# Feed-forward up projections of a two-layer encoder step: seven block products for eight (Strassen's scheme), in exact float32 splits

## The chip, the cores and the metric

The kernel runs on one core of one Trainium2 chip. The metric is the device time of one execution in microseconds. Names: PE is TensorE (matmuls), PEld its weight loads, DVE is VectorE, ACT is ScalarE, POOL is GpSimd, SP is SyncE (which here issues the weight loads).

## The reference, cut to what matters

The kernel evaluates two consecutive encoder layers for two request groups that share the weights: 512 frames of a new stream and 8 x 16 frames of running streams, T = 640 tokens, d_model = 1024. Each layer has a token mixer, a memory cross-attention and a SwiGLU feed-forward, each with an RMS norm in front and a residual add behind. Only the feed-forward and the end of the cross-attention matter here:

```
def swiglu(h, w1, w3, w2):                 # h = rmsnorm(x) * gain, (640, 1024) float32
    return (jax.nn.silu(h @ w1) * (h @ w3)) @ w2     # w1, w3: (1024, 2816), w2: (2816, 1024)
x = x + cross_attn(...)                    # ends with o @ wo, wo: (512, 1024)
x = x + swiglu(rmsnorm(x, g), w1, w3, w2)
```

## The kernel before, in words

Activations lie transposed: `x` (in the trace `resid`) is 128 partitions x 8 rows of 128 features x 640 tokens. Weights stream from HBM through `ring`, four slots of 128 x 2048 elements, loaded by SyncE in the order of use. A product in float32 is made from three products of a coarser type (F32R): each operand is split into a high part (ScalarE copies it into the type) and a low part (VectorE or GpSimd subtracts the high part from the value), and TensorE adds high x high, high x low and low x high in PSUM (`split_product`; `mm` is L798). High parts come from `high_part` and `high_row` (ACT, L1494), low parts from `low_part` (L2033) and `low_row` (L2025). Weight parts lie in `w_split`, rows in `h_split`, gated rows in `g_split`. T is cut into two halves of 320 columns (HT), since a PSUM bank holds 512.

The end of the cross-attention (`wo`): 8 output tiles of 128 features. For each, TensorE does 24 matmuls of 320 columns into one of two PSUM buffers (G), VectorE adds the tile to `x` (`add_residual`, L1997), ScalarE and VectorE split the row for the feed-forward (`ffn_rows`), ScalarE squares it and VectorE sums the squares (L2015, L2018) for the norm. The norm's factor per token is applied after the products, its gain in the split of the rows. GpSimd splits the last two weight chunks of `wo` here (`output_low`, L710).

The feed-forward of a layer goes in two halves of 11 hidden tiles each (HALF). A unit is one hidden tile: two products (w1 and w3) of 8 x 3 x 2 matmuls into the two buffers of G. VectorE takes the first out times the norm factor (L2401), ScalarE applies Silu, VectorE multiplies by the second (L2410), by the factor (L2412), and splits the result into high (L2414) and low (L2416). Meanwhile ScalarE and VectorE split the next unit's two weight pieces of 128 x 1024. After 11 units come 8 down tiles (K = 11 x 128, in two pieces of 6 and 5), each added to `x` (L2444). All of it is in loops on the engines (`Fori`). Each engine follows its own written order, and semaphores tie them: an up piece may be split when the product that read its slot is done, a PSUM buffer is written again when its reader has passed. GpSimd does nothing in the feed-forward but a memset.

## Time and profile before

| | us |
|---|---|
| median of 3 runs | 1813.92 (1813.88 to 1814.5) |
| profiled execution, span from the first to the last instruction | 1812.1 |
| what the median has beside this span | 1.8 |
| PE busy | 1766.3 (97%) |
| DVE busy | 888.0 (49%) |
| ACT busy | 510.9 (28%) |
| POOL busy | 159.2 (9%) |
| feed-forward of layer 0, one piece of PE's work in the chain of waits | 464.64 |
| feed-forward of layer 1, likewise | 457.62 |

An engine's busy time is the time in which it had an instruction under way. The chain of waits follows the execution back from its last instruction, each time to what released it. The profiled execution is one run; its span stands in the second line, and the profile gives no other time of its own.

### The profile page before, as it was taken

The page shows a single profiled execution, that of the slowest core. Times are in us where ns is not written, and L with a number is a line of the kernel's source. Part 1 is how long each engine was busy: PE and PEld are TensorE (multiplying, and loading weights), DVE is VectorE, ACT ScalarE, POOL GpSimd, SP SyncE. Part 2 cuts the span into 40 slices and gives each one's busy share as a digit, 9 for nine tenths or more (in the row PEclk, how much of TensorE's full clock was granted, in tenths as well). Part 3 has the DMA queues.
Part 4 walks back from the last instruction along what each step waited for, and adds up shares of the span by engine and source line. Part 5 has one row for each costly group of instructions (what it writes and reads, how often), then busy time and mean ns, then how long its engine had stood idle before and what let it go on. Part 6 is the DMA issues. An engine that isn't in the chain of part 4 may idle for free.

```text
span 1812.1 us, 27654 instructions
## 1 busy us (share of the span) xinstructions
PE 1766.3 (97%) x11792; PEld 1608.6 (89%) x11792; DVE 888.0 (49%) x1398; ACT 510.9 (28%) x791; POOL 159.2 (9%) x153
## 2 busy tenths in 40 slices
PE   7999998999999999999999999899999999999997
PEld 6566556988999999999999997699799999999997
DVE  3699857557544323444335135644764442244431
ACT  4111254354322111122232144533442111111211
POOL 3011101221000000000023132100110000000000
PEclk9999999999999999999999998999999999999999
DMA  7222420251311122221223224213232112222120
GB/s 252 99 78 92 112 100 7 105 205 64 116 69 55 64 101 71 76 72 48 94 94 49 93 70 177 99 48 140 94 124 85 62 48 87 93 70 82 51 91 31
DMA packets 32059, 161.61 MB, mean 89 GB/s; under 512 B 8600, under 2 KB 9240, under 8 KB 18032
## 3 DMA queue, kind: packets, MB, share of 16 engines
q1 hardware_dynamic: 24032, 121.97, 20.1%
q0 software_dynamic: 7952, 38.60, 6.0%
q8 instruction: 52, 0.85, 0.2%
q14 instruction: 23, 0.19, 0.0%
HBM read 149.87 MB, written 10.42 MB: 88 GB/s over the span
## 4 chain that ended last, share of the span: by engine, by line
PE 93%; DVE 3%; ACT 1%; issue 1%; DMA 0%; POOL 0%; SPq 0%; DVEq 0%; ACTq 0%
PE G L798 88%; PE S L798 2%; PE Q L798 2%; PE Q L1408 1%; ACT work L1494 1%; ACT rstd L1494 0%; DMA ring<-in_w_mk 0%; DVE ev_low L2267 0%; DVE stats L2297 0%; PE Q L1205 0%; DVE stats L2563 0%; DVE work L2310 0%; DVE rstd L2018 0%; ACT mkT L1494 0%; ACT front L1494 0%
## 5 line engine op out<-in xcount | busy, mean ns | idle before, releaser
L798 PE MATMUL G<-h_split,w_split 128*128 128x320 f32 x5184 | 763.6, 309 | 0.0
L798 PEld LDWEIGHTS G<-h_split,w_split 128*128 128x128 f32 x5184 | 760.6, 188 | 0.2 <-issue 0.2
L1494 ACT ACTIVATE w_split<-ring 128x1024 fp32r<-128x1024 f32 (+2 forms) x172 | 165.0, 961 | 750.0 <-PE G L798 750.0
L798 PE MATMUL G<-g_split,w_split 128*128 128x320 f32 x2112 | 310.4, 309 | 0.0
L798 PEld LDWEIGHTS G<-g_split,w_split 128*128 128x128 f32 x2112 | 309.9, 188 | 0.0
L798 PE MATMUL G<-front,ring 128*128 128x128 f32 (+2 forms) x832 | 222.2, 428 | 11.2 <-DMA ring<-in_w_mk 9.4
L2033 DVE TENSOR_TENSOR w_split<-ring,w_split 128x1024 fp32r<-128x1024 f32 (+2 forms) x154 | 166.8, 1084 | 132.4 <-ACT w_split L1494 132.1
L798 PEld LDWEIGHTS G<-front,ring 128*128 128x128 f32 x832 | 132.2, 192 | 99.8 <-issue 96.0
L2410 DVE TENSOR_TENSOR work<-work,G 128x640 f32<-128x640 f32 x44 | 36.1, 821 | 204.1 <-PE G L798 204.1
L2108 DVE SCALAR_TENSOR_TENSOR front<-front,par 128x512 f32<-128x512 f32 x240 | 113.6, 547 | 0.1
L2401 DVE TENSOR_TENSOR work<-G,rstd 128x640 f32<-128x640 f32 x44 | 36.3, 824 | 128.7 <-PE G L798 116.2
L2444 DVE TENSOR_TENSOR resid<-resid,G 128x640 f32<-128x640 f32 x32 | 26.3, 821 | 84.2 <-PE G L798 84.2
L1494 ACT ACTIVATE front<-G 128x640 f32<-128x640 f32 (+3 forms) x44 | 24.4, 573 | 143.8 <-PE G L798 143.8
L798 PE MATMUL G<-front_r,ring_split 128*128 128x320 f32 x384 | 57.3, 310 | 0.0
L798 PEld LDWEIGHTS G<-front_r,ring_split 128*128 128x128 f32 x384 | 56.4, 188 | 0.0
L727 POOL TENSOR_TENSOR w_split<-ring,w_split 128x1024 fp32r<-128x1024 f32 x18 | 43.5, 2415 | 119.2 <-ACT w_split L1494 119.2
L1997 DVE TENSOR_TENSOR resid<-resid,G 128x640 f32<-128x640 f32 x31 | 25.3, 816 | 54.3 <-PE G L798 54.3
L636 POOL DMA_DIRECT2D o_y<-resid x8 | 4.3, 543 | 477.8 <-DVE resid L2444 477.8
L731 POOL DMA_DIRECT2D front<-in_sc_state x4 | 3.6, 900 | 480.7 <-PE G L798 480.7
L1494 ACT ACTIVATE h_split<-resid,par 128x640 fp32r<-128x640 f32 x32 | 26.5, 828 | 46.8 <-DVE resid L1997 45.8
L2416 DVE TENSOR_TENSOR g_split<-work,g_split 128x640 f32 (+1 forms) x44 | 36.3, 826 | 5.0
L2412 DVE TENSOR_TENSOR work<-work,rstd 128x640 f32<-128x640 f32 x44 | 36.3, 824 | 1.5
(310 smaller groups left out, 1765.2 us busy)
## 6 DMA issues: line engine op xcount, KB each, us to landing
ring<-in_w_up0a SPq DMA_DIRECT2D x11, 1024.0 KB, 4.9
ring<-in_w_up0b SPq DMA_DIRECT2D x11, 1024.0 KB, 4.9
ring<-in_w_up1a SPq DMA_DIRECT2D x11, 1024.0 KB, 4.9
ring<-in_w_up1b SPq DMA_DIRECT2D x11, 1024.0 KB, 4.8
front<-in_mem_k POOLq DMA_DIRECT2D x8, 1024.0 KB, 7.2
front<-in_mem_v POOLq DMA_DIRECT2D x8, 1024.0 KB, 11.4
ring<-in_w_down0a SPq DMA_DIRECT2D x8, 704.0 KB, 4.0
ring<-in_w_down0b SPq DMA_DIRECT2D x8, 704.0 KB, 4.1
```

Of the source, the lines that this page charges most:

```text
L727: nc.gpsimd.tensor_tensor(lo, src, hi.bitcast(F32), ALU.subtract).then_inc(split, 1)
L798: return nc.tensor.matmul(out, lhsT, rhs, start=start, stop=stop, **kw)
L1408: m = nc.tensor.transpose(Q[0:z - a, e, a:a + P], fP[it % 2][:, e, a:z], ident)
L1494: return nc.scalar.activation(*a, **k)
L1997: v.tensor_tensor(x[:, j, :], x[:, j, :], src, ALU.add)\
L2033: v.tensor_tensor(lo, src, hi.bitcast(F32), ALU.subtract).then_inc(split, 1)
L2108: ins = v.scalar_tensor_tensor(out=out, in0=src, scalar=tap, in1=out, op0=ALU.mult, op1=ALU.add)
L2401: v.tensor_tensor(tmp[:, j % 2, :], GF[n % 2], ffn_std, ALU.mult).then_inc(read[n % 2], 1)
L2410: v.tensor_tensor(raw, raw, GF[(n + 1) % 2], ALU.mult).then_inc(dve_self, 1)
L2412: v.tensor_tensor(raw, raw, ffn_std, ALU.mult).then_inc(dve_self, 1)
L2416: v.tensor_tensor(lo, raw, hi.bitcast(F32), ALU.subtract).then_inc(read[(n + 1) % 2], 1)
L2444: v.tensor_tensor(x[:, j, :], x[:, j, :], GF[n % 2], ALU.add).then_inc(read[n % 2], 1)
```

## The change

The up projection of one hidden tile is seen as a 2 x 2 block product: the contraction of 1024 in two halves of 4 rows of 128, the tokens in two halves of 320, and the two output columns of blocks are the w1 and the w3 tile. The eight block products become seven (Strassen's scheme in Winograd's form): seven operands from the weights (three blocks as they are and four differences or sums, `SUMS`) times seven from the rows. A product is 4 x 3 matmuls of 320 columns into one PSUM bank. Each operand is still split in high and low: ScalarE the high part (`operand_high`), VectorE the low one (`operand_low`). GpSimd makes the four weight sums of each unit (`weight_sum`) and, at the end of the cross-attention, the row sums (`row_difference`, `row_sums`). The four outputs (C11, C12, C21, C22) are put together from four banks by ScalarE copies, VectorE adds and one GpSimd subtraction (`up_steps`, `ffn_sums`). The weight operands have four slots, in the room of `w_split`.

The hidden tiles go in five passes of 5, 5, 4, 4, 4 units with 8 down tiles after each, so that there are 40 residual adds a layer for 16. The banks of S and Q are used in turn with those of G. The `wo` tiles come in the order 0, 4, 1, 5, 2, 6, 3, 7. The loops are unrolled.

```diff
+PASSES = (5, 5, 4, 4, 4)
+WO = (0, 4, 1, 5, 2, 6, 3, 7)
+UP = (("a11", 0, 0, 0, True), ("diff", 3, "b12-b22", 1, True), ("a", 1, 1, 0, False),
+      ("sums", 6, "b22-b12+b11", 1, False), ("sums", 5, "b12-b11", 2, True),
+      ("a", 2, "b21-b22+b12-b11", 3, True), ("sums", 4, 3, 2, False))
...
 TensorE
+                def up_product(f, i):
+                    kind, row, _, bank, start = UP[i]
+                    u = l * KH + f
+                    pe.wait_ge(op_low, PRODUCTS * u + i + 1)
+                    if start:
+                        bank_wait(("up", f), bank)
+                    elif i < 6:
+                        pe.wait_ge(copied, 2 * u + bank + 1)
+                    else:
+                        pe.wait_ge(c22_read, u + 1)
...
+                    for k in range(4):
+                        if f == 0:
+                            pe.wait_ge(row_low, row_count(l, kind, k))
+                        for wpart, xpart in ((0, 0), (0, 1), (1, 0)):
+                            m = mm(out, w7[:, slot, wpart, k, :], rows7[:, row, xpart, k, :],
...
+                    down_part(p, 0, range(n - 1))
+                    down_part(p, 1, range(1))
+                    down_part(p, 0, range(n - 1, n))
+                    down_part(p, 1, range(1, n))
...
 GpSimd
+            def row_sums(l, k):
+                s4, s1, s2 = (raw7[:, o, 1, k, :] for o in (4, 5, 6))
...
+                nc.gpsimd.tensor_tensor(s1, s1, s2, ALU.add).then_inc(row_sum, 1)
...
+                nc.gpsimd.tensor_tensor(s2, s2, diffs[k], ALU.add).then_inc(row_sum, 1)
...
+                nc.gpsimd.tensor_tensor(s4, s4, s2, ALU.subtract).then_inc(row_sum, 1)
+            def weight_sum(l, f, n):
...
+                if f:
+                    pool.wait_ge(op_low, PRODUCTS * (u - 1) + (2, 5, 4, 6)[n])
...
+                nc.gpsimd.tensor_tensor(wsum[n], a, b, ALU.subtract).then_inc(sum_ready, 1)
+            def ffn_sums(l):
+                for f in range(KH):
+                    if f + 1 < KH and f + 1 not in PASS0:
+                        weight_sums(l, f + 1)
+                    u, b = l * KH + f, f % 2
+                    pool.wait_ge(u3_ready, u + 1)
+                    pool.wait_ge(copied, 2 * u + 2)
+                    nc.gpsimd.tensor_tensor(cc[b][:, 0:HT], raw[b][:, HT:T], cc[b][:, 0:HT], ALU.subtract)\
+                        .then_inc(u2_ready, 1)
+                    if f + 1 in PASS0:
+                        weight_sums(l, f + 1)
...
 ScalarE, one unit
+                    act.wait_ge(up_done, PRODUCTS * u + 1)
...
+                    A(first_part, banks[0], ACT.Copy).then_inc(copied, 1)
+                    up_high(f, 4)
...
+                    A(cc[b][:, 0:HT], banks[1], ACT.Copy).then_inc(copied, 1)
...
+                    up_high(f, 5)
...
+                    up_high(f, 6)
+                    act.wait_ge(c11_read, u + 1)
+                    A(raw[b][:, 0:HT], raw[b][:, 0:HT], ACT.Silu).then_inc(silu, 1)
+                    up_high(f, 7)
+                    up_high(f, 8)
+                    up_high(f, 9)
+                    act.wait_ge(c21_scaled, u + 1)
+                    A(raw[b][:, HT:T], raw[b][:, HT:T], ACT.Silu).then_inc(silu, 1)
+                    up_high(f, 10)
+                for p, n in enumerate(PASSES):
+                    for f in range(PASS0[p], PASS0[p] + n):
+                        up_steps(f)
+                    down_high(l, p, 0)
+                    down_high(l, p, 1)
+                    gate_high(f)
...
 VectorE, one unit
+                    up_low(f, 4)
+                    if f == 0:
+                        rows_low("sums", 3)
+                    up_low(f, 5)
...
+                    v.tensor_tensor(raw[b][:, left], banks[0], std[:, left], ALU.mult).then_inc(c11_read, 1)
+                    if f > PASS0[pass_of(f)]:
+                        gate_low(f - 1)
+                    up_low(f, 6)
...
+                    v.tensor_tensor(raw[b][:, right], banks[1], first_part, ALU.add).then_inc(u3_ready, 1)
+                    up_low(f, 7)
...
+                    v.tensor_tensor(cc[b][:, right], banks[2], raw[b][:, right], ALU.add).then_inc(c22_read, 1)
+                    up_low(f, 8)
...
+                    v.tensor_tensor(cc[b][:, right], cc[b][:, right], std[:, right], ALU.mult)
...
+                    v.tensor_tensor(raw[b][:, left], raw[b][:, left], std[:, left], ALU.mult)
...
+                    v.tensor_tensor(raw[b][:, right], banks[3], raw[b][:, right], ALU.add).then_inc(c21_read, 1)
...
+                    v.tensor_tensor(raw[b][:, right], raw[b][:, right], std[:, right], ALU.mult).then_inc(c21_scaled, 1)
+                    up_low(f, 9)
...
+                    v.tensor_tensor(cc[b][:, left], banks[2], cc[b][:, left], ALU.add).then_inc(c12_read, 1)
...
+                    v.tensor_tensor(raw[b], raw[b], cc[b], ALU.mult).then_inc(g_raw, 1)
+                    up_low(f, 10)
+                for p, n in enumerate(PASSES):
+                    for f in range(PASS0[p], PASS0[p] + n):
+                        up_steps(f)
+                    down_low(p, 0)
+                    down_low(p, 1)
+                    gate_low(f)
```

`up_high(f, i)` and `up_low(f, i)` split operand i of unit f, those from 7 on being the next unit's; operand i + 4 may be split when product i is done. `gate_high` and `gate_low` split the gated tile of the unit before.

## Rows read from the trace of the kernel before

**Rows 1.** The page: span, busy time by engine, PE and its clock in 40 slices.
```profile
span 1812.1 us, 27654 instructions
PE 1766.3 (97%) x11792; PEld 1608.6 (89%) x11792; DVE 888.0 (49%) x1398; ACT 510.9 (28%) x791; POOL 159.2 (9%) x153
PEclk9999999999999999999999998999999999999999
```
**Rows 2.** Chain of waits in order of time: start us, length us, what.
```profile
467.78 464.64 PE G L798 x3168
...
1345.06 457.62 PE G L798 x3120
1802.70 0.83 DVE resid L2444
```
**Rows 3.** Groups by line and shape, whole span: busy us, mean ns; idle before, releaser.
```profile
L2018 DVE TENSOR_TENSOR rstd<-rstd,work 128x640 f32<-128x640 f32 x23 | 18.8, 819 | 1.3 <-ACT work L1494 0.9
L2217 DVE TENSOR_TENSOR front<-front,toks 128x512 f32<-128x512 f32 x5 | 3.5, 692 | 0.2
L2018 DVE TENSOR_TENSOR rstd<-rstd,work 128x256 f32<-128x256 f32 x5 | 2.1, 425 | 0.9 <-ACT work L1494 0.5
L1494 ACT ACTIVATE w_split<-ring 128x640 fp32r<-128x640 f32 x32 | 23.7, 742 | 119.3 <-PE G L798 119.3
L1494 ACT ACTIVATE front<-G 128x512 f32<-128x512 f32 x10 | 6.0, 596 | 52.0 <-PE G L798 52.0
L1494 ACT ACTIVATE mkT<-G 128x256 f32<-128x256 f32 x8 | 3.1, 383 | 17.3 <-PE G L798 17.3
```
**Rows 4.** VectorE in order of time, the starts of two units of the old loop.
```profile
503.02 0.82 DVE L2410 TENSOR_TENSOR work<-work,G 128x640 f32<-128x640 f32 x1 [4.72 <-PE G L798]
...
517.10 0.82 DVE L2410 TENSOR_TENSOR work<-work,G 128x640 f32<-128x640 f32 x1 [4.72 <-PE G L798]
```
**Rows 5.** VectorE and GpSimd in order of time, 310 to 323: start, length from first to last.
```profile
310.97 5.81 POOL L690 TENSOR_TENSOR ring_split<-ring,ev_weights 128x1024 fp32r<-128x1024 f32 x2 [14.38 <-ACT ev_weights L1494]
311.57 7.36 DVE L2267 TENSOR_TENSOR ev_low<-front,ev_high 128x640 fp32r<-128x640 f32 x4
...
319.59 3.02 DVE L2267 TENSOR_TENSOR ev_low<-front,ev_high 128x640 fp32r<-128x640 f32 x4
```
**Rows 6.** The same view, 438 to 446, in the wo stage of layer 0.
```profile
438.54 0.88 DVE L2025 SCALAR_TENSOR_TENSOR h_split<-resid,par,h_split 128x640 fp32r<-128x640 f32 x1 [0.90 <-ACT h_split L1494]
...
439.53 5.34 POOL L710 TENSOR_TENSOR ring_split<-ring,ring_split 128x1024 fp32r<-128x1024 f32 x2 [39.80 <-ACT ring_split L1494]
...
441.05 1.56 DVE L2025 SCALAR_TENSOR_TENSOR h_split<-resid,par,h_split 128x640 fp32r<-128x640 f32 x1 [0.90 <-ACT h_split L1494]
...
442.54 0.81 DVE L1997 TENSOR_TENSOR resid<-resid,G 128x640 f32<-128x640 f32 x1
443.27 2.29 DVE L2015 TENSOR_TENSOR rstd<-work 128x640 f32<-128x640 f32 x1
```
**Rows 7.** GpSimd alone, in order of time: one of 256 elements, one of 1024.
```profile
29.18 0.72 POOL L654 TENSOR_TENSOR mkT<-mkT,rstd 128x256 f32<-128x256 f32 x1 [0.93 <-ACT rstd L1494]
...
964.60 2.41 POOL L727 TENSOR_TENSOR w_split<-ring,w_split 128x1024 fp32r<-128x1024 f32 x1 [5.28 <-ACT w_split L1494]
```
**Rows 8.** The wo stage of layer 0: in order of time, and busy us by engine in windows.
```profile
433.01 26.65 PE L798 MATMUL G<-front_r,ring_split 128*128 128x320 f32 x180
436.81 0.82 DVE L1997 TENSOR_TENSOR resid<-resid,G 128x640 f32<-128x640 f32 x1 [2.26 <-PE G L798]
...
433.00:467.80 34.80, 34.80 (x237) 34.32 (x236) 24.00 (x33) 15.59 (x20) 5.70 (x3) 1.00 0.42 152
```
**Rows 9.** Windows: length; busy PE, PEld, DVE, ACT, POOL (count); clock, DMA, GB/s.
```profile
296.00:320.00 24.00, 21.77 (x97) 12.64 (x96) 20.02 (x17) 11.53 (x17) 6.36 (x3) 1.00 0.03 12
...
1112.00:1118.00 6.00, 2.65 (x19) 2.21 (x18) 5.49 (x8) 2.87 (x9) 2.82 (x6) 0.78 1.01 371
```

More of the change, by code:

```diff
@@ L133, in _pairs, with _pieces, pass_of @@
 def _pairs(tile):
-    return lambda i: TILE0[tile] + 2 * i + 2
+    return lambda i: ("tile", TILE0[tile] + 2 * i + 2)
+def _pieces(name, n=2):
+    p = PIECE0[name]
+    return lambda i: ("split", p + n * (i + 1))
+PRODUCTS = 7
+PASS0 = [sum(PASSES[:p]) for p in range(len(PASSES))]
+TURNS = []
+for _p, _n in enumerate(PASSES):
+    TURNS += [("up", PASS0[_p] + _f) for _f in range(_n)] + [("down", _p)]
+TURN = {turn: t for t, turn in enumerate(TURNS)}
+DOWNS = KD * len(PASSES)
+def pass_of(f):
+    return max(p for p in range(len(PASSES)) if PASS0[p] <= f)
 def _cross_ffn(l):
@@ L546, in piece @@
         def piece(name, u, s):
[L548 to L554 removed]
+            slot = (CHUNK[name] + u) % RING
@@ new lines, in piece @@
+            if name[0] == "d":
+                n = PASSES[int(name[-1])]
+                return (ring[:, slot, 0:n * P],) + tuple(ws[:, s, part, 0:n * P] for part in range(2))
+            w = ring[:, slot, :].rearrange("p (k n) -> p k n", k=KD)
+            src = w[:, :, s * P:(s + 1) * P]
+            parts = [split_weights(name, s, part).rearrange("p (k n) -> p k n", k=KD) for part in range(2)]
+            return src, parts[0], parts[1]
+        ROWS7 = {"a11": slice(0, 1), "a": slice(1, 3), "diff": slice(3, 4), "sums": slice(4, 7)}
@@ new lines, in build, with row_count @@
+        ROW_ORDER = [(kind, k - (kind == "sums")) for k in range(5) for kind in ("a11", "sums", "diff", "a")
+                     if (kind == "sums" and k) or (kind != "sums" and k < 4)]
+        ROW_AT = {row: i + 1 for i, row in enumerate(ROW_ORDER)}
+        def row_count(l, kind, k):
+            return len(ROW_ORDER) * l + ROW_AT[kind, k]
+        UP = (("a11", 0, 0, 0, True), ("diff", 3, "b12-b22", 1, True), ("a", 1, 1, 0, False),
+              ("sums", 6, "b22-b12+b11", 1, False), ("sums", 5, "b12-b11", 2, True),
+              ("a", 2, "b21-b22+b12-b11", 3, True), ("sums", 4, 3, 2, False))
@@ new lines, in cross_and_ffn @@
+                for j in range(KD):
+                    r, k = WO[j], WO[j] % 4
+                    if j % 2:
+                        rows_high("diff", k)
+                    read_wait(act, TILE0[f"wo{l}"] + j)
+                    A(raw7[:, 4:7:2 if j % 2 else 1, 1, k, :][:, 0:2], halves(x[:, r, :]), ACT.Copy,
+                      scale=pr(f"ffn{l}", r)).then_inc(row_part, 1)
+                    if j % 2:
+                        rows_high("a", k)
+                    else:
+                        rows_high("a11", k)
+                        if k:
+                            rows_high("sums", k - 1)
+                    square(x[:, r, :])
+                    if j == 0:
+                        output_high(2)
+                        output_high(3)
+                    if j >= 4:
+                        operand_high(l, 0, j - 4)
@@ L1838, in cross_and_ffn @@
+                for p, n in enumerate(PASSES):
+                    for f in range(PASS0[p], PASS0[p] + n):
+                        up_steps(f)
+                    down_high(l, p, 0)
+                    down_high(l, p, 1)
+                    gate_high(f)
+                    last = p == len(PASSES) - 1
+                    if last and l == 0:
                         log_exp_table()
                     for j in range(KD):
-                        nxt = (down, j + 1) if j < KD - 1 else (f"up{l}b" if half == "a" else "cgu", 0)
@@ L1841, in cross_and_ffn @@
-                        if j < KD - 1 or half == "a" or l == 0:
-                            high_part(*nxt, 0, half_used, KD * (2 * l + (half == "b")) + j + 1)
-                            high_part(*nxt, 1, tile_done, TILE0[down] + j + 1)
-                        if l == 0 and half == "b":
-                            read_wait(act, TILE0[down] + j)
+                        if j < KD - 2:
+                            down_high(l, p, j + 2)
+                        elif not last:
+                            for i in range(2):
+                                operand_high(l, f + 1, 2 * (j - KD + 2) + i)
+                        elif l == 0:
+                            high_part("cgu", 0, j - KD + 2, down_done, DOWNS * (l + 1) - KD + j + 1)
@@ L1846, in cross_and_ffn @@
+                        if last and l == 0:
+                            act.wait_ge(down_read, DOWNS * (l + 1) - KD + j + 1)
                             high_row(hs, j, "mix1")
```

485 lines of the change are left out of this document (313 added, 172 removed).

## The prediction

> **What bounds the kernel now.** The page comes first: TensorE is busy 97% of the span, VectorE 49%, GpSimd 9%, and the clock is full nearly throughout [rows 1]. The chain of waits says where the few idle stretches are. The feed-forward of each layer is one piece without a gap: 464.64 us for 3168 matmuls in layer 0 and nearly the same in layer 1 [rows 2]. That is 0.1467 us a matmul, and no split, gate or residual add shows in it, neither inside a half nor at the change from up to down. So a removed matmul is worth 0.147 us for as long as the other engines stay hidden. The question is how much of their cover is left. For that I read the durations by shape, then one unit of the old loop, then the places where VectorE and GpSimd work at once.
>
> **What is removed.** A hidden tile of 128 took 2 products x 8 x 3 x 2 = 96 matmuls of 320 columns, 14.08 us; the two starts in [rows 4] are 14.08 apart too. Seven products x 4 x 3 = 84 take 12.32 us (1.76 each). 44 units lose 528 matmuls: **-77.4 us**. The down matmuls stay as many (5 + 5 + 4 + 4 + 4 tiles of K against 11 + 11), the weight bytes too.
>
> **Prices of the new small operations.** VectorE: 640 elements 0.82 us, 512 0.69, 256 0.42 [rows 3], so 320 about 0.49 (between 256 and 640). Back to back, the next starts before the one before has ended: four of 640 take 3.02 [rows 5], so each holds the engine 0.73; likewise 0.60 (512) and 0.40 (320). ScalarE: 640 0.74, 512 0.60, 256 0.38 [rows 3], so about 0.45 for 320. GpSimd: 256 elements 0.72, 1024 2.41 [rows 7], so on the line between them 512 takes 1.28 and 320 takes 0.86.
>
> Per unit VectorE now has seven weight lows of 512, eight operations of 320 and two of 640: 8.9 us by pitch, 10.4 by whole durations. ScalarE has seven highs, four of 320, one of 640: 6.7 us. GpSimd has four weight sums of 512 and one of 320: 6.0 us. Each alone fits under 12.32.
>
> **Together they don't fit so easily.** GpSimd starts two operations of 1024 at 310.97, VectorE four of 640 at 311.57: these take 7.36 us where four like them take 3.02 a little later, and GpSimd's two take 5.81 for 2 x 2.41 [rows 5]. 2 x 2.41 + 4 x 0.73 = 7.75, and both end 7.96 after the start: they took turns. Again at 439.53: VectorE's 0.88 and 0.82 become 1.56 and 2.29, but the residual add between them, whose one input is PSUM, keeps its 0.81 [rows 6]. So operations with both inputs in SBUF exclude GpSimd's; those with one in PSUM don't. The second GpSimd operation held VectorE off from 442.61 to 444.87, 2.26 us: some 0.15 of each start is hidden. Of the 17 VectorE operations in a unit twelve are of the first kind, 6.9 us by pitch; with GpSimd's 6.0 that is 12.9 for a unit of 12.32.
>
> I lay one inner unit out, with turns where both ask. From the start of low 4: low 4 0 to 0.69, low 5 to 1.29; sum 1 to 2.42 (the first C11 step beside it); gate low to 3.09; sum 2 to 4.22; low 6 to 4.75; sum 3 to 5.88 (U3 beside it); low 7 to 6.41; the GpSimd difference to 7.12 (C22 beside it); low 8 7.65, scale 8.07; sum 0 to 9.20; scale 9.53, C21 9.95, scale 10.47, low 9 11.0, C12 11.47, product 12.32, low 10; next low 4 at **12.83**. With the five GpSimd starts not hidden it is 13.6; I take 13.1, as several steps arrive within 0.1 us of their ScalarE partner. TensorE feels it through product 6, which waits for the read of C22. In the first unit of a pass that read is done at 9.35 and product 6 is due at 10.56: 1.2 us in hand. Only loops with sums for a following unit are long: two in a pass of four, three in a pass of five; the last is at 12.32. Stall: 2 x 0.78 - 1.2 = 0.4 (three passes) and 3 x 0.78 - 1.2 = 1.1 (two), 3.4 a layer, **+7 us**. Bounds: 12.83 gives 1 us, 13.6 gives 18.
>
> **Change from up to down.** Before, the next down piece was split under the last up product and there were two changes a layer; now there are five, and down pieces 0 and 1 lie in the slots that the last products read. ScalarE's order puts the second Silu ahead of down high 0, VectorE's puts C12 and the gate product ahead of down low 0. From C22's read in the last unit: last product ends 2.3; C12 to 2.84; product (waits for it) to 3.7; low 0 (512 or 640) to 4.32 or 4.45. TensorE, done at 2.3, starts down at about 4.4: 2.1 us, ten times, **+21 us**. Lower bound 0 (the old change cost nothing [rows 2]), upper 4 each, if gate low and low 1 were late too: by the order, the first down part has n-1 tiles of K (2.6 to 3.5 us) to cover them. From down to up nothing is lost: operands 0 and 1 are split while down 7 runs (3.5 us), 2 and 3 under products 0 and 1 (3.5 us) by about 2.0. VectorE in the downs has an add and a low for every 3.5 to 4.4 us: hidden. 24 more residual adds a layer lie there.
>
> **Rows at the end of the cross-attention.** In the wo stage the seven operand rows are made. From the first residual add at 436.81 to the end of wo at 459.66 [rows 8] come 22.8 us, then products 0 to 2 and the statistic (5.3 + 1.1), and row k = 3 of product 3 is due 1.3 later, at about 467.3. Two-SBUF work of VectorE in this time: four a11 and four diff lows of 320 (3.2), four of 640 (3.2), three sums of 960 (3.2), seven squares (5.1), four weight lows (2.4): 17.1 us, against 24.0 busy in all now [rows 8]. GpSimd: two lows of 1024 that it has now [rows 6], 16 of 320, four of 512: 23.7 by durations, 21 held. 17.1 + 21 = 38.1 through what they share, from about 438: ready at 476 to 477. Less if a part of it falls idle or beside the adds, more if PE's own wo tiles wait for adds: 9 us late, and 1 more since C22 of unit 0 comes late behind it: 10 a layer, **+20 us**. Bounds: 0.7 a layer (three sums after the last row, and one ScalarE and one VectorE step: due 467.3, ready 468) to 14 (whole durations).
>
> SyncE's loads keep their order and bytes, unrolled; an up chunk is freed after operand 6's low and wanted over two units on: 4.9 us of landing is covered. At the end the last residual add and store stand as now [rows 2]. The clock: with TensorE busy 21.8 of 24 us it stayed at 2.4 GHz; it fell to 1.2 where TensorE was busy 2.65 of 6 [rows 9]. Gaps of 2 us in 50 don't resemble the second, so nothing for it.
>
> **Sum**: -77.4 + 7 + 21 + 20 = -29.4. The profiled execution spans 1812.1, the median is 1813.92: 1.8 us lie around the span, which the change doesn't touch. 1813.9 - 29.4 = **1784.5 us**.
>
> **Rivals.** (a) Only the changes from up to down cost: GpSimd finds its turns beside PSUM reads and in pauses, and the rows are 1 us late. For it: VectorE's pitch sum of 8.9 is well under 12.32. Against: the 7.96 us in which the two took strict turns [rows 5]. -77.4 + 21 + 2 = -54: 1760. (b) **Slower**: at the shared read path each operation counts whole, start and end too. A unit is then 10.4 + 6.0 less the three operations beside GpSimd (1.5) = 14.9. Stall 2 x 2.6 - 1.2 = 4.0 and 3 x 2.6 - 1.2 = 6.6, 25 a layer; rows 14 a layer; changes 2.5: -77.4 + 50 + 28 + 25 = +26: 1840. It turns slower where the unit passes 14.3. Against it: 2.26 held of 2.41 [rows 6]. (c) The shared path as forecast, but ScalarE and VectorE wait on each other between (high, low, copy, C22), so that the unit is 13.6 to 14 and a change costs 3: -77.4 + 18 to 28 + 30 + 20 = -9 to 0: 1804 to 1814. For it: each VectorE low waits for a ScalarE high that waits for a product. Against: highs stand 3 us before their product.
>
> The Trainium skill, SBUF — State Buffer, "Who interferes with whom", speaks against this change: a VectorE instruction with two SBUF inputs and a GpSimd one that reads SBUF lock each other out for the whole instruction. The traces agree on the lock (7.36 for 3.02). Read strictly, "whole instruction" is rival (b); the 2.26 for 2.41 speaks for a little less.
>
> **Chances.** Forecast 0.50 (1770 to 1800), (a) and better 0.22, (c) 0.19, (b) 0.09. This kernel's measurement can tell about 0.2%, 3.6 us. Faster by more: 0.50 + 0.22 + most of (c) = 0.88; within 0.03; slower 0.09. The range takes the forecast, most of (a) and half of (c): 1762 to 1810.
>
> **What would show it.** 12.32 us between units where TensorE doesn't wait; TensorE's waits by releaser: on VectorE's C22 read in the later units of a pass, on a down low ten times at 2 us, on a row low of the sums once a layer at about 9. GpSimd's weight sums of 512 at 1.28 alone and longer beside lows. If the gaps within passes are absent, (a); if the units run 14 us or more with VectorE and GpSimd never both busy, (b). I am wrong altogether if the seven products don't run at 0.147 us a matmul.

## The result, and the profile after

Seven products made the kernel slower: **1831.34 us** (median of 4 runs, 1827.61 to 1831.69) against 1813.9 beside it, a ratio of 1.009 (95% interval 1.0078 to 1.0102). Forecast were 1784.5 us and a range up to 1810. The profiled execution spans 1829.5, 17.4 more than that of before, so the account below goes by spans.

The page, answering [rows 1]: span, busy time, the granted clock of TensorE (PE) in 40 slices.

```profile
span 1829.5 us, 28059 instructions
PE 1723.5 (94%) x11264; PEld 1552.0 (85%) x11264; DVE 1196.1 (65%) x1918; ACT 683.0 (37%) x1229; POOL 512.0 (28%) x405
PEclk9999999999899999999999998999979999999999
```

528 matmuls are gone, yet PE is busy only 42.8 us less where 77.4 were to go, and its share of the span fell from 97% to 94%. Two things took the rest and more: idle time, and matmuls that ran at a lower clock. Who ended PE's idle time stands in its waits (engine, buffer and line, what was waited for: us in all, times, longest):

```profile
PE G L944 <- DVE resid L2266: 19.3, 5, 5.9
PE G L944 <- DVE w_split L2757: 12.8, 6, 2.2
...
PE S L944 <- DVE w_split L2757: 8.2, 4, 2.0
PE G L944 <- DVE work L2733: 6.4, 14, 0.9
...
PE Q L944 <- DVE work L2733: 4.6, 10, 0.6
```

Two costs of the forecast are there as it described them. L2757 is the low part of a down piece: ten waits, 21.0 us. L2733 is the read of C22: 24 waits, 11.0 us. The third is not: the forecast's 20 us were one wait a layer of about 9 us for a low part of the row sums, and no such wait exists. L2266 is the residual add, and it is the surprise: 19.3 us in five waits, four of them in the `wo` stage, 5.9 and 3.5 in each layer (the fifth, 0.6, is elsewhere and was there before). The forecast gave them no number. PE in order of time through this stage in layer 0, where before it ran 26.65 us without a gap [rows 8] (start, length, instruction, idle time before and releaser):

```profile
433.50 9.05 PE L944 MATMUL G<-front_r,ring_split 128*128 128x320 f32 x60
448.41 16.47 PE L944 MATMUL G<-front_r,ring_split 128*128 128x320 f32 x96 [5.87 <-DVE resid L2266]
468.40 5.33 PE L944 MATMUL G<-front_r,ring_split 128*128 128x320 f32 x24 [3.52 <-DVE resid L2266]
...
481.24 3.54 PE L944 MATMUL S<-ffn_rows,w_split 128*128 128x320 f32 x12 [3.12 <-issue]
...
494.43 5.88 PE L944 MATMUL G<-ffn_rows,w_split 128*128 128x320 f32 x39
```

For the 3.12 us before 481.24 the profile names no releaser. Unit 1 starts at 494.43, 60.9 us after 433.50, where all but 12 of the `wo` matmuls are still to come. With all matmuls back to back these `wo` tiles and unit 0 take 26.5 + 13.4 (the statistic for the norm included) = 39.9. In layer 1 the stretch is 61.6 long. That is 42.7 us more for the two layers. The windows below give the stretch in both layers, the four units behind it in layer 0, and the 40 us of before that answer to it (length; busy PE, PEld, DVE, ACT, POOL; granted clock, DMA share, GB/s). After:

```profile
433.50:494.43 60.93, 47.33 (x272) 44.52 (x271) 40.40 (x53) 32.96 (x50) 39.20 (x28) 0.86 0.25 87
1319.97:1381.57 61.60, 48.30 (x271) 46.23 (x270) 41.96 (x53) 32.96 (x50) 38.87 (x28) 0.83 0.24 86
494.43:546.40 51.97, 50.13 (x338) 49.16 (x336) 47.89 (x69) 24.20 (x47) 22.13 (x16) 1.00 0.09 26
```

Before:

```profile
433.01:472.90 39.89, 39.89 (x272) 39.41 (x270) 25.94 (x35) 20.59 (x25) 5.70 (x3) 1.00 0.37 133
```

In the row stage VectorE (DVE) stands idle for 20.5 us and GpSimd (POOL) for 21.7 of 60.9. Taken together they look fuller: added up from the trace, at least one of the two had an instruction under way in 53.8 us of the 60.9. So these windows alone don't tell load from order; experiments 3 and 4 do. PE is busy 47.33 for as many records (272) as take 39.89 before, because the granted clock is 0.86 there: a part of them ran at 1.2 GHz, the rest at 2.4. In layer 1 it is busy 48.30 at a granted clock of 0.83. So of the 42.7 us in both layers 26.9 are idle time of PE and 15.8 are matmuls that took longer. In the units behind, VectorE is busy 47.89 of 51.97.

Why the second `wo` tile had to wait 5.87 us is seen on VectorE, GpSimd and ScalarE in order of time:

```profile
437.31 0.82 DVE L2266 TENSOR_TENSOR resid<-resid,G 128x640 f32<-128x640 f32 x1 [2.25 <-PE G L944]
...
447.13 0.49 DVE L2663 TENSOR_TENSOR ffn_rows<-work,ffn_rows 128x320 fp32r<-128x320 f32 x1 [7.10 <-ACT ffn_rows L1690]
447.54 0.81 DVE L2266 TENSOR_TENSOR resid<-resid,G 128x640 f32<-128x640 f32 x1
```

```profile
441.11 4.68 POOL L795 TENSOR_TENSOR ring_split<-ring,ring_split 128x1024 fp32r<-128x1024 f32 x2 [40.89 <-ACT ring_split L1690]
445.75 0.85 POOL L808 TENSOR_TENSOR work<-front 128x320 f32<-128x320 f32 x1
```

```profile
446.63 0.47 ACT L1690 ACTIVATE ffn_rows<-work 128x320 fp32r<-128x320 f32 x1 [4.66 <-POOL work L808]
```

GpSimd made its two weight lows of `wo` first (4.68 us) and then the first row difference (0.85). ScalarE's high part of that difference waited for it, VectorE's low part for the high one, and VectorE stood 7.10 us in front of this low part. It takes its instructions in order, and the next one was the residual add that frees PE's bank. VectorE had an add to do that was ready; an operation of 0.49 us stood in front of it and waited for a chain that began behind GpSimd's two long ones.

The steady units behind it look as they were laid out. VectorE, the start of one unit and of the next (of the lines shown L2723, L2729 and L2733 read PSUM, the others have both inputs in SBUF), and GpSimd beside it:

```profile
513.30 0.49 DVE L2723 TENSOR_TENSOR work<-S,rstd 128x320 f32<-128x320 f32 x1
513.71 1.36 DVE L2708 TENSOR_TENSOR g_split<-work,g_split 128x640 fp32r<-128x640 f32 x1
515.00 1.78 DVE L2677 TENSOR_TENSOR w_split<-ring,w_split 128x512 fp32r<-128x512 f32 x1
516.70 0.48 DVE L2729 TENSOR_TENSOR work<-S,front 128x320 f32<-128x320 f32 x1
517.10 1.38 DVE L2677 TENSOR_TENSOR w_split<-ring,w_split 128x512 fp32r<-128x512 f32 x1
518.41 0.48 DVE L2733 TENSOR_TENSOR work<-Q,work 128x320 f32<-128x320 f32 x1
...
526.34 0.49 DVE L2723 TENSOR_TENSOR work<-G,rstd 128x320 f32<-128x320 f32 x1
```

```profile
512.71 1.68 POOL L834 TENSOR_TENSOR mkT<-ring 128x512 f32<-128x512 f32 x1 [4.43 <-DVE w_split L2677]
514.53 1.69 POOL L834 TENSOR_TENSOR mv<-ring,mkT 128x512 f32<-128x512 f32 x1
516.37 1.57 POOL L834 TENSOR_TENSOR mv<-ring,mv 128x512 f32<-128x512 f32 x1
517.89 1.32 POOL L857 TENSOR_TENSOR work<-work 128x320 f32<-128x320 f32 x1
```

From 513.30 to 526.34 is a unit of 13.04 us (forecast 13.1, with 12.83 and 13.6 as bounds). The lows of 512 grow from 0.69 to 1.78 and 1.38, the gate low from 0.82 to 1.36, while the three reads of PSUM keep 0.48. GpSimd's sums grow from 1.29, as they take alone (at 581.84), to 1.57 to 1.69. The two took turns, and the trace records no idle time of VectorE between 513.30 and 526.34.

**The account** of the 17.4 us, each term from PE's starts, waits and busy times:

| | forecast | measured |
|---|---|---|
| matmuls removed | -77.4 | -77.4 |
| inside passes, units of 13.04 for 12.32 | +7 | +16.4 |
| ten changes from up to down | +21 | +21.0 |
| `wo` stage and unit 0, both layers: PE idle | +20 | +26.9 |
| `wo` stage and unit 0, both layers: matmuls at the lower clock | 0 | +15.8 |
| half clock behind changes | 0 | +7.7 |
| last down tiles of layer 0: starts 5.03, 3.85, 3.85, 3.67 apart for 3.52 | 0 | +2.3 |
| rest, in small pieces | 0 | +4.7 |
| sum | -29.4 | +17.4 |

### The profile page after: what moved, and what is told of

Read it like the earlier page. It is cut to its first block, busy times and chain, and to the rows that moved or that the text cites. A ratio compares the mean times of both kernels' runs of the same rounds, so it can differ in the third digit from the quotient of the medians.

```text
span 1829.5 us, 28059 instructions
## 1 busy us (share of the span) xinstructions
PE 1723.5 (94%) x11264; PEld 1552.0 (85%) x11264; DVE 1196.1 (65%) x1918; ACT 683.0 (37%) x1229; POOL 512.0 (28%) x405
## 4 chain that ended last, share of the span: by engine, by line
PE 77%; DVE 13%; issue 4%; ACT 4%; POOL 1%; DMA 0%; SPq 0%; DVEq 0%; ACTq 0%; POOLq 0%
PE G L944 54%; PE S L944 13%; PE Q L944 9%; DVE w_split L2677 3%; DVE g_split L2708 1%; ACT work L1690 1%; ACT w_split L1690 1%; PE Q L1604 1%; DVE work L2733 1%; DVE w_split L2757 1%; ACT rstd L1690 1%; DVE work L2729 1%; POOL ring_split L795 1%; DVE work L2723 1%; ACT front L1690 1%
## 5 line engine op out<-in xcount | busy, mean ns | idle before, releaser
L1690 ACT ACTIVATE w_split<-ring 128x512 fp32r<-128x512 f32 (+2 forms) x232 | 157.0, 681 | 352.3 <-PE G L944 243.4
L944 PE MATMUL G<-ffn_rows,w_split 128*128 128x320 f32 x1680 | 252.9, 310 | 6.4 <-DVE work L2733 6.4
L944 PEld LDWEIGHTS G<-ffn_rows,w_split 128*128 128x128 f32 x1680 | 247.2, 188 | 9.7 <-DVE w_split L2677 9.7
L944 PEld LDWEIGHTS G<-g_split,w_split 128*128 128x128 f32 x1344 | 201.8, 192 | 14.5 <-DVE w_split L2757 14.4
L944 PE MATMUL S<-ffn_rows,w_split 128*128 128x320 f32 x1152 | 177.8, 313 | 6.6 <-issue 6.2
L944 PEld LDWEIGHTS S<-ffn_rows,w_split 128*128 128x128 f32 x1152 | 173.2, 191 | 7.6 <-issue 6.7
L2757 DVE TENSOR_TENSOR w_split<-ring,w_split 128x512 fp32r<-128x512 f32 (+1 forms) x80 | 68.1, 862 | 148.6 <-ACT w_split L1690 148.6
L2677 DVE TENSOR_TENSOR w_split<-ring,w_split 128x512 fp32r<-128x512 f32 x132 | 136.0, 1030 | 36.7 <-ACT w_split L1690 36.5
L944 PE MATMUL G<-h_split,w_split 128*128 128x320 f32 x960 | 143.3, 310 | 0.5 <-DVE h_split L2294 0.5
L944 PEld LDWEIGHTS G<-h_split,w_split 128*128 128x128 f32 x960 | 140.9, 188 | 1.1 <-DVE h_split L2294 0.8
L944 PE MATMUL Q<-ffn_rows,w_split 128*128 128x320 f32 x864 | 133.4, 310 | 6.0 <-DVE work L2733 4.6
L944 PEld LDWEIGHTS Q<-ffn_rows,w_split 128*128 128x128 f32 x864 | 127.7, 188 | 8.8 <-DVE w_split L2677 8.8
```

The lines of the kernel that those rows point to most:

```text
L944: return nc.tensor.matmul(out, lhsT, rhs, start=start, stop=stop, **kw)
L1690: return nc.scalar.activation(*a, **k)
L2677: v.tensor_tensor(lo, src, hi.bitcast(F32), ALU.subtract).then_inc(op_low, 1)
L2757: v.tensor_tensor(lo, src, hi.bitcast(F32), ALU.subtract).then_inc(split, 1)
```

## The experiments

"A" and "B" are the theories as each expectation names them. Times are set beside runs of the kernel before on the same chip (1813.82 to 1814.58). The stage is told as its length in layer 0, from the point that is 433.50 in the changed kernel to the start of unit 1 (60.9 there). Kernels that leave work out (1, 4, 7 and 12) don't compute the result; they only price the work.

**1. Take away GpSimd's weight sums** but for 2 of each 128 columns.

```diff
-nc.gpsimd.tensor_tensor(wsum[n], a, b, ALU.subtract).then_inc(sum_ready, 1)
+nc.gpsimd.tensor_tensor(wsum[n][:, :, 0:2], a[:, :, 0:2], b[:, :, 0:2], ALU.subtract).then_inc(sum_ready, 1)
```

> The weight sums on GpSimd are formed over 2 of each 128 columns only (64 times less data), with the same waits. Theory A (GpSimd and VectorE share the read path): the inner units fall from 13.03 to 12.32 us, so the 16.6 us of stalls inside the passes go, and some 3 us of the stage in front: about 1810 us. Theory B (the 13.03 us are the chain product, ScalarE high, VectorE low, C22 read, and would be there without GpSimd): units stay at 12.9 to 13.0, 1827 us or more.

1806.03 (1803.96 to 1806.82), ratio 0.995 (0.9933 to 0.9966): 25 us less than the changed kernel. PE in time:

```profile
490.63 12.48 PE L944 MATMUL G<-ffn_rows,w_split 128*128 128x320 f32 x84
502.95 7.20 PE L944 MATMUL S<-ffn_rows,w_split 128*128 128x320 f32 x48
```

Units start 12.32 us apart, without a wait. So the 0.72 us over 12.32 came from GpSimd's sums and not from ScalarE and VectorE waiting on each other. The cut takes away both the turns with GpSimd and the wait for a sum to be ready; that the turns were it is read from VectorE's steady unit above, which has lengthened operations and no idle time. Inside the passes this is 16.4 us; 3.2 more came off the row stage of layer 0, which holds weight sums too (57.75), and 4.9 off that of layer 1.

**2. Split the down piece earlier**: high 0 ahead of the second Silu, low 0 ahead of C12 and the gate product, in a pass's last unit.

```diff
 ScalarE and VectorE alike, in up_steps
                     up_low(f, 9)
+                    if f + 1 == PASS0[pass_of(f)] + PASSES[pass_of(f)]:
+                        down_low(pass_of(f), 0)
                     dve.wait_ge(up_done, done + 7)
...
-                    down_low(p, 0)
                     down_low(p, 1)
```

> In the last unit of each pass down piece 0 is split ahead of the second Silu (ScalarE) and ahead of C12 (VectorE). If the order written out makes the 2.1 us at each of the ten changes from up to down, they fall to about 0.5: -16 us. If the 3.4 us stretches at half clock right behind five of these gaps come from the gaps, they go too, some 1.5 us each: -23 us in all, 1808 us. If the clock falls for another reason, -16 us and slow stretches as often as before: 1815 us.

1800.93 (1799.42 to 1802.41), ratio 0.9923 (0.9906 to 0.9939), 30.4 us less than the changed kernel (23 expected) and already under the kernel before. The first change from up to down:

```profile
540.74 5.44 PE L944 MATMUL Q<-ffn_rows,w_split 128*128 128x320 f32 x36
546.27 35.46 PE L944 MATMUL G<-g_split,w_split 128*128 128x320 f32 x240
```

All ten gaps are gone. They were 21.0 us; another 7.7 belonged to matmuls at half clock behind five of them. In the changed kernel the same 240 matmuls took 35.48 us behind one gap of 2.18 and 37.00 behind the next, and 18 took 2.90 or 4.39 behind two gaps of 2.05:

```profile
548.55 35.48 PE L944 MATMUL G<-g_split,w_split 128*128 128x320 f32 x240 [2.18 <-DVE w_split L2757]
...
649.76 37.00 PE L944 MATMUL G<-g_split,w_split 128*128 128x320 f32 x240 [2.18 <-DVE w_split L2757]
...
903.01 2.90 PE L944 MATMUL S<-g_split,w_split 128*128 128x320 f32 x18 [2.05 <-DVE w_split L2757]
...
1626.49 4.39 PE L944 MATMUL S<-g_split,w_split 128*128 128x320 f32 x18 [2.05 <-DVE w_split L2757]
```

```profile
1626.50:1630.90 4.40, 4.40 (x20) 4.40 (x21) 1.27 (x2) 0.10 (x1) 0.00 (x0) 0.62 0.41 119
```

The window of the last one has a granted clock of 0.62 with PE busy all the while. With the gaps away, no such stretch is left behind a change: the down phases of 240 matmuls all take 35.46. In the `wo` stage and unit 0, which keep their waits, the slow matmuls stay.

**3. GpSimd's first row difference ahead of its two weight lows of `wo`.**

```diff
+                row_difference(l, 0)
                 for i in range(2, 4):
                     output_low(l, i)
...
-                    row_difference(l, k)
+                    if k:
+                        row_difference(l, k)
```

> GpSimd makes the first row difference ahead of its last two weight lows for wo, not behind them. Theory A (order: VectorE stands 7.1 us in line for this difference, and its second residual add behind it): the gap of 5.9 us in TensorE at the start of the row stage goes in both layers, -8 to -12 us: about 1821. Theory B (load: the stage is as long as the sum of the work through the shared path, as the prediction had it): the gap comes back later in the stage, -3 us at most: 1828 or more.

1823.32 (1822.4 to 1825.1), ratio 1.0049 (1.0032 to 1.0066): 8 us less. PE's first gap fell from 5.87 to 2.07, the one of 3.52 stayed; the stage is 56.7 long.

```profile
444.42 8.84 PE L946 MATMUL G<-front_r,ring_split 128*128 128x320 f32 x48 [2.07 <-DVE resid L2268]
...
464.93 5.32 PE L946 MATMUL G<-front_r,ring_split 128*128 128x320 f32 x24 [3.52 <-DVE resid L2268]
```

Not one operation is fewer here. The stage became 4.2 us shorter in layer 0 and 3.7 in layer 1 by order alone. PE was busy 46.38 in it for 47.33, so 0.9 of the 4.2 came back through the clock.

**4. Take away most of GpSimd's row work** (8 of 320 columns of each difference and sum), the order as it is.

```diff
-nc.gpsimd.tensor_tensor(diffs[k], raw7[:, 5, 1, k, :], raw7[:, 4, 1, k, :], ALU.subtract)
+nc.gpsimd.tensor_tensor(diffs[k][:, 0:8], raw7[:, 5, 1, k, 0:8], raw7[:, 4, 1, k, 0:8], ALU.subtract)
 and likewise in row_sums
```

> Row differences and row sums on GpSimd are formed over 8 of 320 columns only, in the same order behind the same lows. Theory A (order): the gap of about 5 us behind the two lows of 1024 stays in each layer, what comes after it shrinks: -8 us a layer, about 1815. Theory B (load): GpSimd's 14 us of row work a layer were what made the stage long, so its length and the waits of unit 0 go nearly back to none: -18 us a layer or more, about 1795.

1825.69 (1824.94 to 1825.96), ratio 1.0062 (1.0045 to 1.0079): 5.6 us less in all, the stage 58.9 long. That is less than either theory expected (1815 by order, 1795 by load). The first gap stays at 5.21 with a difference that costs next to nothing:

```profile
447.28 17.09 PE L944 MATMUL G<-front_r,ring_split 128*128 128x320 f32 x96 [5.21 <-DVE resid L2266]
```

So the wait before the second tile was not GpSimd's row work but its place behind the weight lows.

**5. The order of the row stage**, on top of experiment 2: VectorE adds tile j to `x` before it splits the rows of tile j-1, ScalarE squares before it takes the high parts of the sums, and VectorE makes GpSimd's two weight lows (ScalarE their high parts a tile later).

```diff
                 def rows_after(j):
+                    if j:
+                        row_lows(j - 1)
+                    if j == 1:
+                        for i in range(2, 4):
+                            ...
+                            v.tensor_tensor(lo, src, hi.bitcast(F32), ALU.subtract).then_inc(wo_split, 1)
```

> Beside the down piece split early (as in the run before): in the wo stage VectorE adds tile j before it splits the rows of tile j - 1, ScalarE squares before it splits the sums, and VectorE, not GpSimd, makes the last two weight lows. The work is the same. Theory A (order: TensorE waits for residual adds that stand in line behind row lows, each at the end of a chain over ScalarE and GpSimd): the gaps of 5.9 and 3.5 us go and most of unit 0's 7.4: 8 to 15 us a layer, 1771 to 1785 us. Theory B (load through the shared path): the stage stays within 3 us a layer of what it was: 1795 or more.

1790.4 (1789.53 to 1790.92), ratio 0.9863 (0.9846 to 0.9879), 10.5 less than experiment 2; the stage is 55.4 long. That lies between the two numbers expected and proves neither theory alone: more came back than the load would allow, less than order would give if it were everything. Nor is the work quite the same: the two weight lows, 4.68 us on GpSimd, take 2.83 on VectorE, so up to 1.9 of the 5.5 us can be load. The waits on adds are short now; a wait for the last row's low part in product 0, after nine of its twelve matmuls, has come up behind them:

```profile
446.85 7.30 PE L942 MATMUL G<-front_r,ring_split 128*128 128x320 f32 x48 [1.05 <-DVE resid L2265]
...
471.40 7.08 PE L942 MATMUL S<-ffn_rows,w_split 128*128 128x320 f32 x27 [5.38 <-DVE ffn_rows L2668]
```

**6. The four row differences on VectorE too**, which takes GpSimd out of the first link of the chain (and the weight lows a tile later).

```diff
+                    if j % 2 == 0:
+                        k = WO[j] % 4
+                        v.tensor_tensor(diffs[k], raw7[:, 5, 1, k, :], raw7[:, 4, 1, k, :], ALU.subtract)\
+                            .then_inc(row_diff, 1)
```

> As the run beside it, and the four row differences a layer are made by VectorE (0.4 us each held) instead of GpSimd (0.86), the lows for wo one tile later. Theory A: little either way, within 4 us of the run beside it. Theory B: 2 us a layer less through the shared path, 4 us faster.

1790.02 (1789.22 to 1790.91), ratio 0.9862: the same as experiment 5, the stage 55.1 long. Theory B, which expected 4 us less, finds no support. As far as this run can tell, which moved the weight lows as well, the passing of the difference from engine to engine no longer counts in this order.

**7. Experiment 5 with both kinds of GpSimd's work cut**, as in 1 and 4.

> The first of these three with GpSimd's weight sums over 2 of each 128 columns and its row operations over 8 of 320: GpSimd holds the shared path hardly at all. Both theories: the 16.6 us inside the passes go. Theory A: the row stage gains 1 to 3 us a layer more: 18 to 23 us under the first of these. Theory B: the row stage gains 8 us a layer or more: over 32 us under it.

1757.12 (1756.76 to 1757.3), ratio 0.9679 (0.9663 to 0.9696), 33.3 less than experiment 5, the number of theory B (over 32). 15.8 of it lie inside the passes, and the stage went from 55.4 to 47.85 (8.3 less in layer 1):

```profile
480.06 12.48 PE L942 MATMUL G<-ffn_rows,w_split 128*128 128x320 f32 x84
```

So once the order is mended, GpSimd's load is worth 7.5 us or more a layer in this stage. 47.85 is still 8 over the 39.9 of the matmuls. PE is busy 43.3 of it, so 3.4 of the 8 are matmuls at the lower clock (granted 0.93) and 4.5 are idle time; no run here took these apart by engine.

**8. Less work with two SBUF inputs on VectorE**: the second norm factor moved from the gated units (two multiplications of 320 a unit) to the down tiles, with the exchange of experiment 9.

```diff
-                    v.tensor_tensor(cc[b][:, right], cc[b][:, right], std[:, right], ALU.mult)
...
-                    v.tensor_tensor(raw[b][:, left], raw[b][:, left], std[:, left], ALU.mult)
...
-                        v.tensor_tensor(x[:, j, :], x[:, j, :], down_out(p, j), ALU.add).then_inc(down_read, 1)
+                        v.tensor_tensor((raw[0], cc[0])[j % 2], down_out(p, j), std, ALU.mult).then_inc(down_scaled, 1)
+                        v.tensor_tensor(x[:, j, :], x[:, j, :], (raw[0], cc[0])[j % 2], ALU.add).then_inc(down_read, 1)
```

> On top of the reordered rows (1790.4 us): the second norm factor, a number per token, is taken out of the units (two multiplications of 320 with both inputs in SBUF, 0.8 us held) and put on the down tiles (one multiplication of 640 from PSUM for each of 40 a layer); in layer 0's last pass the square comes ahead of the row low. Theory A (an inner unit is the sum of turns on the shared path and VectorE): 13.03 - 0.8 = 12.23 us is under TensorE's 12.32, so the stalls inside the passes nearly go, some 12 to 16 us, less 0 to 4 for VectorE's longer steps in layer 0's last down pass: 1775 to 1780 us. Theory B (the unit is a chain over ScalarE and C22's read, in which these two stand behind C22): units stay at 13.0 and the time at 1788 or more.

1794.34 (1793.95 to 1796.68), ratio 0.989 (0.9875 to 0.9905): 7.9 us slower than experiment 9 beside it and far from the 1775 to 1780 of theory A. Two things happened. The units did shrink, to 12.61 from start to start here (12.32 had been expected), 9.5 us in all:

```profile
513.37 12.77 PE L942 MATMUL G<-ffn_rows,w_split 128*128 128x320 f32 x84
525.98 7.20 PE L942 MATMUL S<-ffn_rows,w_split 128*128 128x320 f32 x48
```

But the down tiles waited, since a bank came free only with the second of two operations, and in layer 0's last down phase VectorE had more to do than before:

```profile
PE S L942 <- DVE resid L2793: 5.2, 8, 0.9
PE G L942 <- DVE resid L2793: 3.0, 4, 1.0
...
PE Q L942 <- DVE resid L2793: 1.7, 3, 0.6
```

**9. Experiment 5 with one exchange in the last down tiles of layer 0**: the square ahead of the row's low part.

```diff
-                            low_row(hs, j, "mix1", KD)
                             add_square("down0", j)
+                            low_row(hs, j, "mix1", KD)
```

> On top of the reordered rows (1790.4 us): in layer 0's last down pass alone VectorE adds the square ahead of the row low, filling the 0.9 us in which it waits for ScalarE. The step there was 3.85 us for TensorE's 3.52; it falls to about 3.5 or less: -2 us, 1788.5. Nothing changes if the 3.85 us come from ScalarE.

1786.44 (1785.99 to 1787.5), ratio 0.9848 (0.9834 to 0.9861): 4 us less than experiment 5, with 2 expected. The tiles come 3.52 apart (904.88, 908.40) as PE alone would take. Of 4 us, 2.3 are the account's term; 1.1 more lie right behind it, at the start of layer 1 (from the last down tile to the steady stream behind the norm 9.73 us for 10.79).

**10. Experiment 8 with the bank released by the multiplication**, and the factor left in the units in the last pass of layer 0.

```diff
-                            pe.wait_ge(down_read, DOWNS * l + KD * p + j - 1)
+                            if l == 0 and p == len(PASSES) - 1:
+                                pe.wait_ge(down_read, DOWNS * l + KD * p + j - 1)
+                            else:
+                                pe.wait_ge(down_scaled, (DOWNS - KD) * l + KD * p + j - 1)
```

> As the run with the factor behind the down tiles, but the multiplication out of PSUM, not the add behind it, releases the bank, and layer 0's last pass keeps its factor in the units. The 9.9 us that TensorE waited for residual adds in the down phases go, the units stay at 12.5 to 12.6: 1776 to 1779 us. If the shorter units were not what costs less, but only moved, it stays at the 1786 us of the run without the factor moved.

1779.93 (1779.66 to 1780.49), ratio 0.9809 (0.9795 to 0.9822): 6.5 less than experiment 9 and 14.4 less than 8; 1776 to 1779 had been expected. Two things changed at once, and the two traces tell them apart. The nine down phases in which the multiplication now releases the bank are 9.7 us shorter together: that is the release. Layer 0's last down phase (28.4 for 33.3) and the start of layer 1 behind it (9.75 for 13.57) are 8.7 shorter, against 1.4 that the units of that pass cost more: that is mainly the factor kept in the units there.

**11. The order of the row stage once more**: ScalarE makes the high parts of the last two weight chunks of `wo` right behind tile 0, and VectorE splits the last row of a11 ahead of a weight operand.

```diff
-                    if j == 1:
+                    if j == 0:
                         output_high(2)
                         output_high(3)
...
                     if j == KD - 1:
                         rows_low("a11", 3)
+                        operand_low(0, 2)
...
-                    if j >= 4:
+                    if j >= 4 and j != KD - 2:
                         operand_low(0, j - 4)
```

> On top of the run beside it: the last two weight chunks of wo are split behind tile 0 instead of tile 1, and VectorE splits the last a11 row ahead of a weight operand. Theory A (what is left of the row stage is partly order): 1 us at the first gap and 1 to 2 at the 5.4 us before the last a11 row, in both layers, 1772 to 1775. Theory B (VectorE and GpSimd are in turns without a pause from there on, so order can't help): within 1.5 us of the run beside it.

**1776.47** (1776.12 to 1778.02), ratio 0.9792 (0.9779 to 0.9806): 3.5 less than experiment 10 (5 to 8 less had been expected by order, up to 1.5 by load), the stage 53.7 long. This is the fastest kernel with all of the work in it, 54.9 us under the changed kernel and 37.9 under the one before, run beside it. Its page, with PE at 96%:

```profile
span 1774.5 us, 28059 instructions
PE 1705.9 (96%) x11264; PEld 1536.5 (87%) x11264; DVE 1244.2 (70%) x1914; ACT 688.4 (39%) x1229; POOL 502.9 (28%) x401
```

**12. Experiment 11 with the cut of experiment 4.**

> The fastest version (1776.5 us) with GpSimd's row differences and row sums over 8 of 320 columns, its weight sums whole. In the order of the changed kernel the same cut gave 5.6 us in all. If order had hidden the cost of the load there, it shows now: 4 to 6 us a layer, 1765 to 1769. If the load of the row operations was never what counted, about 3 us a layer as before: 1771 or more.

1765.21 (1764.42 to 1766.54), ratio 0.9734 (0.9718 to 0.975): 11.3 less than experiment 11, the stage down from 53.7 to 47.85. The cut of GpSimd's row work, worth 5.6 us in the order of the change, is worth 11.3 in the better order, as expected (1765 to 1769). We read this so: in the order of the change half of its cost lay hidden under waits that were there anyway.

## Why the prediction was wrong

**The step that failed is the term for the rows at the end of the cross-attention**: +20, with 0.7 to 14 a layer as bounds, measured 42.7, or 21.0 and 21.7 a layer. Of the 46.8 us between forecast and result this term has 22.7. It failed in two ways.

The first is its method. It added up what VectorE and GpSimd had to put through what they share from 438 on (38.1 us) and set that against PE's end. What it left out is the order. The chain of tile, add, difference on GpSimd, high part on ScalarE, low part on VectorE, next add was never walked. The row of before that shows the risk is among those quoted: GpSimd's two weight lows at 439.53 for 5.34 us [rows 6], exactly where the change places the first difference behind them. Experiment 3 shows 4.2 and 3.7 us a layer for this one place. Experiments 5 and 11 bring 7.2 a layer in all (60.9 to 53.7) with no work left out; up to 1.9 of that can be the two weight lows, which cost less on VectorE. The phrase "more if PE's own wo tiles wait for adds" named the mechanism and gave it no number; the upper bound took whole durations and no waits, so it bounded the load only. The last low part of the sums, forecast ready at 476 to 477, was ready at 486.0:

```profile
484.88 1.14 DVE L2660 TENSOR_TENSOR ffn_rows<-front,ffn_rows 128x960 fp32r<-128x960 f32 x1
```

By then PE had waited elsewhere, so the wait of 9 us for it never came. PE's idle time in this stage, forecast at 20, came to 26.9 and stayed under the upper bound of 28. That is luck: it came from other waits than the forecast one. The load itself has no single price: 2.8 a layer for the row work in the order of the change (experiment 4), 5.6 in the better one (12), 7.5 with the weight sums of this stage (7).

The second is the clock. "Nothing for it" was wrong by 15.8 us in this stage and by 7.7 behind the changes from up to down, 23.5 together, half of what the forecast missed. The rows of before, 2.65 busy of 6 us [rows 9], were taken as the nearest likeness, and gaps of 2 us and more in a nearly full stream were waved through. The quoted rows show nothing in between, and that called for a bound. The clock fell beside waits: in the stage PE's busy time is 47.33 in the changed kernel, 46.38 in experiment 3 and 43.61 in experiment 11, for 39.89 before. How much of the 15.8 a full clock alone would give back is not shown; matmuls that run faster could have waited longer for the rows instead.

**Inside the passes** the mechanism and the unit were right and the sum was short: 16.4 for 7, still under the bound of 18. The unit was 13.04 for 13.1, C22's read in a pass's first unit was done 9.49 behind its start (in the unit that starts at 583.87; forecast 9.35), so the reserve was 1.07 for 1.2. VectorE in order of time, this read and the next:

```profile
592.87 0.49 DVE L2733 TENSOR_TENSOR work<-Q,work 128x320 f32<-128x320 f32 x1
...
606.58 0.48 DVE L2733 TENSOR_TENSOR work<-G,work 128x320 f32<-128x320 f32 x1
```

The first loop took 13.71 us, by VectorE's order since the gate low of the unit before, which holds VectorE 0.73, is in the second unit and not in the first. So the reserve was gone at once, and each loop cost 0.52 to 0.72. The first pass of a layer, which starts behind the late rows, never had the reserve (its unit 1 waits 0.85 at 506.00). Experiment 1 settles that it is GpSimd's share: 12.32 with the sums away. That speaks against rival (c), and rival (b), with units of 14.9, never appeared. A slower kernel, which the forecast gave 0.09, came by another way than (b): the total was on its side, but its unit price was refuted.

The lock that the Trainium skill describes (SBUF — State Buffer, "Who interferes with whom") agrees with the rows: VectorE's two-input operations in SBUF doubled to 1.38 to 1.78 beside GpSimd's, those with a PSUM input kept 0.48 to 0.49. Its "whole instruction" is a little too much: laid out by pitch (from one start to the next) the unit came to 12.83 to 13.6, by whole durations to 14.9, and it measured 13.04.

**The changes from up to down** were right to the tenth: ten gaps of 2.05 to 2.2, 21.0 us, for 21; the releaser was the down low as forecast. **The last down tiles of layer 0** (2.3) were not looked at: VectorE has an add, a low part and the sum of the squares there for each 3.52 us of PE. The products themselves ran at 0.147 us a matmul (12.32 for 84).

How much the order gives in all: experiment 9 has the same operations as the changed kernel and takes 1786.44, 44.9 us less. Only two weight lows a layer moved from GpSimd to VectorE, which by their durations (4.68 and 2.83) is at most 3.7 of it; the rest is order, the clock that came back with it included.

What stays open: the 8 us that the row stage keeps with GpSimd's work nearly gone (experiment 7; in 12 with its row work nearly gone), what the lower clock costs in that stage by itself, and why five gaps of some 2.1 us were followed by 1.2 GHz and five others not.

## What to carry to other kernels

Walk through a stage with a new hand-over between engines in order of time, tile by tile, and not only by sums of load: ask of each in-order engine what stands behind its first waiting instruction, and give that a number in the upper bound. Put the operation that frees another engine's buffer (here the residual add, the down piece's low part, the multiplication that empties a bank) ahead of all that merely has to be done. And price a reserve in the first loop of a pass against the loop that really follows it, which may hold an operation more than the first. Where a change lets gaps into a full stream of matmuls, give the clock a number of its own in the upper bound.

## What the runs showed of the hardware beyond that

A gap of TensorE can cost more than its length. Behind five of ten gaps of 2.05 to 2.2 us, in streams otherwise full, matmuls ran at the lower of the two levels, 1.2 GHz, for a while: 37.00 for 35.48 us and 4.39 for 2.90, a granted clock of 0.62 in the window of 4.4 us. It came to 1.5 us each, and where the gaps were taken away (experiment 2), it was gone. In the `wo` stage and unit 0, with waits of 5.9, 3.5 and 3.1 us close together, the same matmuls took 7.4 us longer in layer 0 and 8.4 in layer 1. Where an engine's share is worth little under other waits, its price cannot be read from taking it away: the same cut gave 5.6 us in one order and 11.3 in another.
